# The first norm's modulation in a fused diffusion-backbone kernel: from row products and VectorE sums to column products on TensorE

## The edit

All four blocks are made on PE as columns: each 128 x 128 square of `w_ada` is the stationary operand, and the two conditioning vectors are two moving columns (16 matmuls for each of the eight loads). The two halves of the contraction go to two places of PSUM bank 7 and are added by DVE, with the bias, in `ada1_evac`. The sums on DVE, the rows, their copies on ACT and their transposes are gone. A buffer of the ring of six is given back when PE has used it, where before it was when DVE had finished its first sum. In PE's order loads 0 to 2 are used between the last transposes, 3 and 4 behind them, and 5 to 7 between `first_tiles(0, 0)` and the others, which now run together. The high parts of weights 2 and 3 (`hi`) move on ACT to ahead of the last slice's `h1_parts`, and their low parts (`lo`) on DVE to behind `ada_unit(1)`.

```diff
--- before.py
+++ after.py
@@ -61,10 +61,9 @@
 AB = AC // P
 KH = KT // 2
 ADA1_BLOCKS = (2, 0, 3, 1)
-ROW_BLOCKS = (0, 1)
-ACC_BLOCKS = (2, 3)
 N_LOAD1 = 2 * len(ADA1_BLOCKS)
-N_ADA1 = N_LOAD1 - 2
+N_ADA1 = N_LOAD1
+ADA1_COL = (0, 400)
 N_ADA2 = 3 * DM // AC
 N_ADA3 = DM // AC
 ADA1_RING = 6
@@ -212,12 +211,10 @@
         assert past_gates + 4 * H * P <= M0
         assert top[0] <= nc.sbuf_usable_end, (top[0], nc.sbuf_usable_end)
         top[0] = tmp_at
-        arow = place("arow", [2, 2, AC], tmp_at + 4 * 4 * AC + 8 * AC)
         aacc = place("aacc", [P, 2, AC], tmp_at)
         top[0] = tmp_at + 4 * 2 * AC
         adaw = place("adaw", [P, 2, 2, AC])
         aacc_side = place("aacc_side", [P, 2, AC], tmp_at + 4 * 4 * AC + 8 * AC)
-        aacc0 = place("aacc0", [P, 2, AC], M0 + 4 * (KT - 1) * T)
         gi = place("gi", [P, P], hacc_at + 16384)
         onesr = place("onesr", [P, P], hacc_at + 16384 + 512)
         gsum = place("gsum", [P, NT, NGATE], hacc_at + 16384 + 1024)
...
@@ -693,7 +690,7 @@
 
             def load_ada1(i):
                 if i >= ADA1_RING:
-                    sp.wait_ge(acc1_ready, 1)
+                    sp.wait_ge(pe_ada, i - ADA1_RING + 1)
                 blk, half = ADA1_BLOCKS[i // 2], i % 2
                 sp.dma_start(adaw1[:, i % ADA1_RING, :, :], ada_v[:, half * KH:(half + 1) * KH, blk * AC:(blk + 1) * AC]
                              ).then_inc(ada1_in[i % ADA1_RING], 16)
@@ -1121,27 +1118,18 @@
 
             n_half = NTAP * FT // 2
 
-            def ada1_rows(i):
+            def ada1_cols(i):
 
                 pe.wait_ge(ada1_in[i % ADA1_RING], 16 * (i // ADA1_RING + 1))
-                if i == 6:
-                    pe.wait_ge(arow_ready, 1)
-                for k in range(KH):
-                    kk = (i % 2) * KH + k
-                    last = mm(ps[0:2, 6, :], colv[:, V_C + kk:V_CC + kk + 1:V_CC - V_C], adaw1[:, i % ADA1_RING, k, :],
-                              start=(kk == 0), stop=(kk == KT - 1))
-                last.then_inc(pe_ada, 1)
-
-            def ada1_cols(j):
-
-                pe.wait_ge(arow_ready, j + 1)
-                if j == 1:
+                if i == N_LOAD1 // 2:
                     pe.wait_ge(ada_a, 1)
                 for b in range(AB):
-                    blk = ROW_BLOCKS[j] * AB + b
-                    last = nc.tensor.transpose(ps[:, 7, 2 * blk:2 * blk + 2], arow[:, j % 2, b * P:(b + 1) * P],
-                                               ident[0:2, 0:2])
-                return last
+                    col = ADA1_COL[i % 2] + 2 * (ADA1_BLOCKS[i // 2] * AB + b)
+                    for k in range(KH):
+                        kk = (i % 2) * KH + k
+                        last = mm(ps[:, 7, col:col + 2], adaw1[:, i % ADA1_RING, k, b * P:(b + 1) * P],
+                                  colv[:, V_C + kk:V_CC + kk + 1:V_CC - V_C], start=(k == 0), stop=(k == KH - 1))
+                last.then_inc(pe_ada, 1)
 
             def acc_cols(bank, col, acc):
 
@@ -1151,25 +1139,17 @@
                                   start=(w == 0), stop=(w == 1))
                 return last
 
-            def ada1_acc_cols(a):
-
-                pe.wait_ge(acc1_ready, a + 1)
-                if a == 1:
-                    pe.wait_ge(ada_a, 1)
-                acc_cols(7, 2 * ACC_BLOCKS[a] * AB, [(aacc0, aacc)[a][:, w, :] for w in both]).then_inc(pe_ada, 1)
-
             x_transposes(0)
             pe.wait_ge(rows_silu, 1)
             nc.tensor.transpose(ps[:, 7, 0:NV], rowsv[0:NV, :], ident[0:NV, 0:NV]).then_inc(pe_rows, 1)
-            for t in range(1, 7):
+            for t in range(1, 6):
                 x_transposes(t)
             pe.wait_ge(cols_ready, 1)
-            ada1_rows(2)
-            x_transposes(7)
-            ada1_rows(3)
-            x_transposes(8)
-            ada1_acc_cols(0)
-            ada1_cols(0).then_inc(pe_adaT, 1)
+            for i in range(3):
+                ada1_cols(i)
+                x_transposes(6 + i)
+            ada1_cols(3)
+            ada1_cols(4)
 
             def ada2_cols(j):
 
@@ -1194,13 +1174,10 @@
                         last.then_inc(pe_unit, 1)
 
             first_tiles(0, 0)
-            ada1_rows(6)
-            first_tiles(0, 1)
-            ada1_rows(7)
-            first_tiles(0, 2)
-            ada1_cols(1)
-            ada1_acc_cols(1)
-            first_tiles(0, 3)
+            for i in range(5, N_LOAD1):
+                ada1_cols(i)
+            for k in range(1, KH):
+                first_tiles(0, k)
             pe.wait_ge(rowsd_in, 32)
             pe.wait_ge(ada_a, 2)
             for j in range(2):
@@ -1709,10 +1686,6 @@
                 fn(xT[:, :, chunk(t)], ps[:, 2 * (t % 3):2 * (t % 3) + 2, :].rearrange("p a (k n) -> p (a k) n", n=P),
                    ACT.Copy).then_inc(xT_out, 1)
 
-            def arow_evac(j):
-                act.wait_ge(pe_ada, (2, 5)[j])
-                fn(arow[:, j % 2, :], ps[0:2, 6, :], ACT.Copy).then_inc(arow_ready, 1)
-
             def x_norm(t):
                 act.wait_ge(nmr_ready, t + 1)
                 fn(xt[:, t, :], xt[:, t, :], ACT.Identity, scale=rstd[:, t % 4, :], bias=nmr[:, t % 4, :]).then_inc(xn_ready, 1)
@@ -1734,18 +1707,14 @@
             for t in range(1, NT):
                 x_norm(t)
                 xT_evac(t - 1)
+            xT_evac(NT - 1)
             hi(0)
             hi(1)
-            arow_evac(0)
-            xT_evac(NT - 1)
-            for k in range(KH):
+            for k in range(KT - 1):
                 h1_parts(k)
-            arow_evac(1)
-            h1_parts(KH)
             hi(2)
             hi(3)
-            for k in range(KH + 1, KT):
-                h1_parts(k)
+            h1_parts(KT - 1)
             act.wait_ge(wg_in, 16)
             fn(wg2[:, :, 0:NGATE], wgr[:, :, :], ACT.Copy).then_inc(wghi_ready, 1)
             act.wait_ge(pe_rows, 2)
@@ -2551,11 +2520,17 @@
                           bc(colv[:, V_BADA + b0:V_BADA + b1].unsqueeze(2), [P, b1 - b0, 2]), ALU.add)
 
             def ada1_evac(half):
-                if half == 0:
-                    dve.wait_ge(pe_adaT, 1)
-                ada_evac(7, A_SH1 + half * KH, A_SH1 + (half + 1) * KH)
-                link(ada_evac(7, A_SC1 + half * KH, A_SC1 + (half + 1) * KH))
+
+                dve.wait_ge(pe_ada, (half + 1) * N_LOAD1 // 2)
                 ks = slice(half * KH, (half + 1) * KH)
+
+                def cols(c0):
+                    return ps[:, 7, c0:c0 + 4 * KT].rearrange("p (j b w) -> p j b w", j=2, w=2)[:, :, ks, :]
+
+                out = adaT[:, 0:2 * KT, :].rearrange("p (j b) w -> p j b w", j=2)[:, :, ks, :]
+                bias = colv[:, V_BADA:V_BADA + 2 * KT].rearrange("p (j b) -> p j b", j=2)[:, :, ks]
+                link(tt(out, cols(ADA1_COL[0]), bc(bias.unsqueeze(3), [P, 2, KH, 2]), ALU.add))
+                link(tt(out, out, cols(ADA1_COL[1]), ALU.add))
                 tsc(ada1p[:, 0, ks, :], adaT[:, A_SC1 + half * KH:A_SC1 + (half + 1) * KH, :], 1.0, None, ALU.add
                     ).then_inc(ada_a, 1)
                 dve.wait_ge(ada_a, half + 1)
@@ -2568,45 +2543,13 @@
                 dve.wait_ge(h1hi_ready, k + 1)
                 tt(h1lo[:, k, :], xT[:, k, :], h1hi[:, k, :].bitcast(F32), ALU.subtract).then_inc(h1lo_ready, 1)
 
-            def ada1_acc(a, i):
-
-                n, out2 = 4 * a + i // KH, (aacc0, aacc)[a]
-                if i % KH == 0:
-                    dve.wait_ge(ada1_in[n], 16)
-                    dve.wait_ge(cols_ready, 1)
-                for w, v0 in enumerate((V_C, V_CC)):
-                    src, s_col, out = adaw1[:, n, i % KH, :], colv[:, v0 + i:v0 + i + 1], out2[:, w, :]
-                    if i == 0:
-                        last = tsc(out, src, s_col, None, ALU.mult)
-                    else:
-                        last = stt(out, src, s_col, out, ALU.mult, ALU.add)
-                if i < KT - 1:
-                    link(last)
-                else:
-                    last.then_inc(acc1_ready, 1)
-
-            for i in range(KT):
-                ada1_acc(0, i)
+            ada1_evac(0)
             lo(0)
             lo(1)
-            ada1_evac(0)
-            ada1_acc(1, 0)
-            ada1_acc(1, 1)
-            h1_lo(0)
-            ada1_acc(1, 2)
-            ada1_acc(1, 3)
-            h1_lo(1)
-            ada1_acc(1, 4)
-            ada1_acc(1, 5)
-            h1_lo(2)
-            ada1_acc(1, 6)
-            ada1_acc(1, 7)
-            h1_lo(3)
-            dve.wait_ge(pe_ada, N_ADA1)
+            for k in range(KH):
+                h1_lo(k)
             ada1_evac(1)
             h1_lo(KH)
-            lo(2)
-            lo(3)
 
             def graw_evac(g):
                 dve.wait_ge(pe_gate, g + 1)
@@ -2738,6 +2681,8 @@
             ada_unit(0)
             h1_lo(6)
             ada_unit(1)
+            lo(2)
+            lo(3)
             h1_lo(7)
             ada_unit(2)
             ada_unit(3)
```

(4 more changed lines are left out.)

## The program it belongs to

```python
def modulate(x, shift, scale):
    return x * (1.0 + scale[:, None, :]) + shift[:, None, :]

def trunk_layer(x, cond, rows, cols, st0, p):
    B, L, _ = x.shape
    ada = jax.nn.silu(cond) @ p['w_ada'] + p['b_ada']      # (1024) @ (1024 x 6144)
    sh1, sc1, g1, sh2, sc2, g2 = jnp.split(ada, 6, axis=-1)
    h = modulate(layer_norm(x), sh1, sc1)
    proj = h @ p['w_in']
    ...
```

## Baseline

| | before |
|---|---|
| device time, median of 3 | 1335.63 us (1334.93 to 1335.65) |
| the profiled execution | 1335.38 us, span 1333.6 us |
| PE busy over the span | 1259.7 us (94%) |
| DVE busy over the span | 1046.1 us (78%) |
| ACT busy over the span | 590.8 us (44%) |
| chain that ended last, share on PE | 71% |
| in 0 to 105 us: row products on PE (L1131) | 32 matmuls, 14.4 us |
| in 0 to 105 us: sums on DVE (L2582, L2580) | 32 instructions, 21.6 us |
| in 0 to 105 us: projection's first tiles on PE (L1191) | 144 matmuls, 53.7 us |

### One profiled run, no edit

How to read it: one execution, slowest core, us unless ns; L and a number is a source line. 1 busy time by engine, 2 the same in 40 slices (tenths; PEclk the granted TensorE clock), 3 DMA queues, 4 the chain that set the end, 5 groups by cost and what they waited for, 6 DMA issues and landing times.

```text
span 1333.6 us, 21789 instructions
## 1 busy us (share of the span) xinstructions
PE 1259.7 (94%) x7739; PEld 1165.2 (87%) x7739; DVE 1046.1 (78%) x1518; ACT 590.8 (44%) x1023; POOL 665.3 (50%) x505
## 2 busy tenths in 40 slices
PE   5899999899998899988899999999999999999996
PEld 3689999799997777888899999999999988888885
DVE  8564799993567688879968777877785689879898
ACT  6442223355336725555345444544453455445430
POOL 1000999743243111227787978797877874300011
PEclk9899999899999999999999999999999999999999
DMA  9532332363335443212445354535453579955892
GB/s 339 161 85 74 84 103 72 115 203 101 89 106 193 139 130 113 71 49 79 124 148 175 121 184 159 165 115 186 142 178 114 189 258 331 360 153 177 290 325 107
DMA packets 164851, 210.28 MB, mean 158 GB/s; under 512 B 10567, under 2 KB 102819, under 8 KB 164515
## 3 DMA queue, kind: packets, MB, share of 16 engines
q1 hardware_dynamic: 164286, 204.47, 46.4%
q0 software_dynamic: 288, 4.72, 0.9%
q10 hardware_dynamic: 197, 0.06, 0.0%
HBM read 161.49 MB, written 47.72 MB: 157 GB/s over the span
## 4 chain that ended last, share of the span: by engine, by line
PE 71%; POOL 12%; DVE 7%; ACT 3%; issue 3%; DMA 2%; SPq 0%; DVEq 0%; POOLq 0%; ACTq 0%
PE ps L1589 11%; PE ps L1587 11%; PE ps L1588 11%; PE ps L1239 8%; PE ps L1620 6%; PE ps L1621 6%; PE ps L1622 6%; PE ps L1191 2%; POOL poolB L2292 1%; PE ps L1465 1%; PE ps L1464 1%; PE ps L1463 1%; PE ps L1131 1%; PE ps L1150 1%; POOL poolA L2292 1%
## 5 line engine op out<-in xcount | busy, mean ns | idle before, releaser
L3045 DVE SCALAR_TENSOR_TENSOR ps<-gs,taps,ps 128x945 f32<-128x945 f32 (+2 forms) x176 | 215.9, 1227 | 56.3 <-ACT ps L2003 50.9
L1239 PE MATMUL ps<-h1hi,whi 128*128 128x384 f32 x432 | 154.0, 356 | 1.9 <-DVE wlo L2565 1.9
L2368 POOL TENSOR_TENSOR rstd<-mv,neghalf 128x1 f32<-128x1 f32 x27 | 25.1, 930 | 258.1 <-DVE mv L3222 156.9
L1239 PE MATMUL ps<-h1lo,whi 128*128 128x384 f32 x432 | 146.5, 339 | 0.0
L1239 PE MATMUL ps<-h1hi,wlo 128*128 128x384 f32 x432 | 146.4, 339 | 0.0
L1620 PE MATMUL ps<-dwhi,uhi 128*128 128x512 f32 x290 | 113.1, 390 | 1.3 <-POOL dwlo L2225 1.3
L1622 PE MATMUL ps<-dwhi,ulo 128*128 128x512 f32 x290 | 112.8, 389 | 0.0
L1621 PE MATMUL ps<-dwlo,uhi 128*128 128x512 f32 x290 | 112.8, 389 | 0.0
L2225 POOL TENSOR_TENSOR wlo<-raw,whi 128x512 fp32r<-128x512 f32 x46 | 65.4, 1424 | 78.8 <-ACT whi L1692 42.7
L1587 PE MATMUL ps<-thi,xhi 128*128 128x288 f32 x320 | 95.0, 297 | 4.4 <-issue 3.5
L1589 PE MATMUL ps<-thi,xlo 128*128 128x288 f32 x320 | 95.1, 297 | 0.0
(11 more groups left out here) (434 smaller groups left out, 4006.5 us busy)
## 6 DMA issues: line engine op xcount, KB each, us to landing
raw<-in_w_up SPq DMA_DIRECT2D x78, 256.0 KB, 4.6
u_rows<-val SPq DMA_DIRECT2D x22, 576.0 KB, 2.9
adaw<-in_w_ada SPq DMA_DIRECT2D x24, 512.0 KB, 4.0
st<-in_w_down SPq DMA_DIRECT2D x22, 512.0 KB, 4.3
t_rows<-st SPq DMA_DIRECT2D x11, 1024.0 KB, 5.0
raw<-in_w_in SPq DMA_DIRECT2D x40, 256.0 KB, 4.3
w_raw<-in_w_down SPq DMA_DIRECT2D x33, 256.0 KB, 5.5
v_raw<-u_rows SPq DMA_DIRECT2D x33, 256.0 KB, 5.3
```

Of the source, the lines that this page charges most:

```text
L1239: last = mm(ps[:, bank, 0:GN], a[:, n % 2, k * P:(k + 1) * P], b[:, kk, grp(g)], start=(kk == 0 and a is whi and b is h1hi), stop=(kk == K ...
L3045: step(stt(a3[:, ro, co], g3[:, ri, ci], taps[:, tap:tap + 1], a3[:, ro, co], ALU.mult, ALU.add), 2 + m)
```

## A guess before measuring

The prediction took PE to bound the stretch from 42.13 us on, with DVE's sums beside the chain. Gains of 3.8, 3.6 and 3 us less 2.5 for the clock made about 8 us: 1328 us, range 1323.5 to 1333.

## On the chip

Slower: a run takes 2.0% more time than it did.

The changed kernel is slower: 1363.31 us median of four runs (1358.07 to 1366.36) against 1335.64 us (1334.93 to 1336.27), a ratio of 1.0197 with a 95% interval of 1.0173 to 1.0220: slower by 1.7 to 2.2%.

The account below looks back on a forecast made before the run.

Parts of the forecast that it names:

- each load costs 16 matmuls, 1.9 us by the partition sums: Column products on PE: each load of w_ada was priced at 1.9 us, like partition sums of the same shape.
- one more slow stretch: First tiles after three two-column products in a row: one further stretch at the 1.2 GHz level, costing 2.5 us.
- strongest way to slower: Column products hold PE and first tiles at 1.2 GHz, 3.7 us each, giving 1339 us; chance of slower 0.05.
- The start: Ahead of the first tile: four loads of 1.9 us between the last transposes let it start about 3.8 us earlier.
- Between the tiles: Among the first tiles: three 1.9 us loads replace two row products, transposes and partition sums, saving 3.6 us.
- The wait before the second half: Ahead of the last 54 matmuls: the 5 us wait for modulation shrinks to some 2 us, saving 3 us.

## Looking back

### Why the prediction was wrong

The prediction said 1328 us, with a range of 1323.5 to 1333; the kernel took 1363.3. It took PE as the bound of the stretch and put DVE's sums beside the chain, and that fits what was measured: 20.5 us less of DVE work brought nothing. The two causes of the loss both lie in what one load (1 MB of `w_ada`) of column products costs: how many records it has, and at which clock they run.

**The number of records.** The step that failed was "each load costs 16 matmuls, 1.9 us by the partition sums". The partition sums are the matmuls that add DVE's sums over the partitions. The duration was read from a row of 16 recorded matmuls, but these came from 8 in the code: `acc_cols` has four blocks times two vectors. Each f32 product stands in the trace as two records, each with its own weight load (the 32 row products of the kernel before are 16 in the code); the transposes and the tiles' products, whose operands are rounded to fp32r, stand there once. A load of the change is 16 in the code, 32 records, and 3.5 to 3.6 us at full clock, not 1.9; for all eight that is 28 to 29 us and not 15. The old row products had been read from their time on the chain (3.53 us a load), which holds both records of each product, so one side of the comparison was counted in full and the other by half. Column products replace 18.4 us on the old chain (four row products of 3.5 to 3.6, partition sums of 1.68 and 1.88, transposes of 0.35 and 0.34), so even at full clock they take 10 us more.

The Trainium skill, "TensorE: Matmul & The Clock Gate", section "LDWEIGHTS (loading the stationary operand)", has the load's time go with its columns, by P / 1.2 in ns; for 128 columns that is an estimate of 107 ns. The spacing of the records at full clock agrees, with 108 to 112 ns (3.47 and 3.58 us for 32). The loads' own records do not: they last 191 ns on average with 128 moving columns and overlap. At the 1.2 GHz level the spacing is 207 to 218 ns, about twice the estimate, and the measurement decides. "FP8 and Floating Point Precision", section "TensorE Precision Notes", also of the Trainium skill, gives a true f32 product four passes through the array. The trace agrees in time: two records of 219 ns for 256 columns are 438 ns, where the gates' fp32r products take 174 ns for 384 columns (8.34 us for 48, at full clock), which by proportion is an estimate of 116 ns for 256, so that 438 are about four of them.

**The clock.** The prediction counted 2.5 us for one more slow stretch, and took all else at 2.4 GHz. Measured, the granted clock was 0.50 from 27 to 60 us, with column products and a few transposes ahead of it, and again in 70 to 80, within the row of the last three loads. A load went from 3.5 us at full clock to 6.6 and 7.0, and the transposes between the loads from 0.9 to 1.8 us. Widening the moving operand from 2 to 128 columns, with the same number of weight loads, held the clock at 1.00 in 27 to 52 us, brought the products from 47.6 to 29.7 us, and took the kernel from 1.0197 to 1.0003 of the time before. So the main cause of the measured outcome is this: products with two moving columns, in a long row, ran at the 1.2 GHz level, and that is worth 26 us by these ratios (24.1 us between the two profiled spans), nearly all that the kernel lost, with nothing left out. The doubled number of records works with it: at full clock it costs what the change would else have gained (9.5 us, 1.0003 against 0.9932); at the low clock it costs 28 us, as the kernel with half of the products left out and two columns took 0.9989 of the time before. The prediction had named the low clock as its strongest way to slower, at 1339 us, and gave slower a chance of 0.05. Its time was too low since it also had half the records: 3.7 us a load, where 6.6 to 7.0 were measured.

**How near the sum came for the work that it counted.** With half of the products left out and the two vectors repeated to 128 moving columns, the kernel took 0.9932 times the time before, or about 1327 of 1336 us, where the sum gave 1328. That is in part luck, since two smaller terms missed and nearly cancelled. PE's idle time before the second half grew from 1.4 to 3.2 us, where 3 us less had been counted. And the slow stretches became fewer, where one more had been counted for 2.5 us: the first 18 tile matmuls took 4.96 us in place of 5.72, and the next 54 ran at a granted clock of 1.00, where 18 of them had taken 4.82 us before.

**The start.** The first tile was to start 3.8 us earlier. It started at 60.1 us, 18 later. With half of the products and 128 columns it started at 37.6 us, 4.6 earlier than before, so the step held for the work that was counted.

**Between the tiles.** The three loads there were to take 5.6 us in place of 9.3; they took 15.6. With 128 columns and all products they took 10.8, still more than the row products, transposes and partition sums that they replace. With 128 columns and half of the products they took 5.4.

**The wait before the second half.** It was counted as 5 us that shrinks to 2. On the chain before, 5 us do lie between the two stretches of tiles, but PE ran the 18 matmuls of the fifth slice in them, and its idle time there was 0.8 us for the modulated slice and 0.6 for the weights. After, it is 1.5 us for the weights' low part, and 3.2 us with 128 columns, with all products or half of them. There was at most 1.4 us to be had, and one cannot take a gap on the chain for idle time of the engine.

**What stays open.** Why two moving columns bring the low level is not shown, nor what widths between 2 and 128 do. Of the 28.4 us between the profiled spans, 22.5 stand at the end of the first tiles. The rest comes later, between 475 and 1100 us: the first matmul of the second norm's product with the up weights is 26.8 us late (651.6 against 624.8), and the last ones 28.4. In 588 to 652 us the granted clock is 0.97, where the kernel before had 1.00. The kernel with 128 columns also goes from 1.3 us late after the first tiles to 4.3 at the end. All seven profiled edits, the changed kernel among them, fall back by 3 to 6 us in this way against the one profiled execution of the kernel before (1335 us), but that kernel itself spread over 1335 to 1344 us in its later runs. Whether these 3 to 6 us belong to the change or to that one execution was not settled.

### What to carry to other kernels

Before a price is taken from a row of the profile, divide its count by the number of instructions that the code issues there: here f32 products are recorded twice, and transposes and fp32r products once. A group's time on the chain is the safer figure. A matrix-vector product with the matrix stationary pays a full weight load for each square, 3.5 to 3.6 us for 1 MB of f32 here at full clock, as much as with the vector stationary and the matrix moving. At the low clock it took 6.6 to 7.0 us, and the first 18 tile matmuls behind it took 4.58 us, where they took 3.39 with 128 moving columns. Here repeating the two vectors to 128 moving columns kept the clock at 1.00 for 3.58 us a load; with 256 the columns cost as much as the clock gave.

### What the hardware showed that was not expected

- PE was busy in all of 27 to 52 us and yet at the 1.2 GHz level: 25.00 of 25.00 us busy at a granted clock of 0.50 with 2 moving columns, against 1.00 with 256 columns and the same busy time. A full busy share in the profile, which counts matmuls that overlap, did not vouch for the clock.
- The same load took 3.5 us between 384-column matmuls, at full clock, and 6.6 to 7.0 us in a long row of such loads.
- 128 moving columns cost hardly more than 2 at full clock (3.58 against 3.47 us a load), and 256 cost twice that (7.00 us). In the first 105 us the weight loads' idle time ahead of these products was 1.1 us with 128 columns and 8.1 us with 256, so with 256 they wait for the columns.
